# Decoder layer on eight cores: reordered first loads, DMA transposes in the last stage, split output stores, new priorities

## What was changed

Eight things change. The first constants (CPK) go ahead of x on the SyncE queue, and the other x pairs go ahead of most constants on the GpSimd queue, the fourth pair now among them. In the first four groups the mixer's norm is scaled on VectorE, not ScalarE. In stage C the norm (all tiles but the last two) and the embedding rows (all tiles) are turned by a DMA transpose on the SyncE queue. The gain of that norm is multiplied into the gate weights, once. The dependence tracker resolves 128 rows of a DRAM access, where it had a limit of 64. In the very last tile a multiplication goes from GpSimd to VectorE. The scheduler's model of loads and fill is altered. MOVES is replaced (about 110 lines of numbers, not shown).

```diff
-        return [... for (lo, hi) in _intervals(pairs)]
+        return [... for (lo, hi) in _intervals(pairs, 128)]
...
-                spare = s - max(free[e], WARM) - 0.9 - (4.0 if late is not None and late.dma else 0.0)
+                spare = s - max(free[e], ops[self.warm].fin + 1.0) - 0.9 - (4.0 if late is not None and late.dma else 0.0)
...
         memset("dve", ONEB[:], 1.0)
+        dma(CPK[:, 0:192], cpk[:, 0:192])
         load_x(GROUPS[0], one=True)
-        dma(CPK[:, 0:192], cpk[:, 0:192], eng="pool")
-        dma(rp, rpk[:, 0:2, :], eng="pool")
         dma(WU2[0].rearrange("p k n -> p (k n)"), w_u2[0], eng="pool")
-        load_x(GROUPS[1], eng="pool")
+        load_x(GROUPS[1], eng="pool", one=True)
         dma(WU2[1].rearrange("p k n -> p (k n)"), w_u2[1], eng="pool")
+        load_x(GROUPS[2], eng="pool", one=True)
+        load_x(GROUPS[3], eng="pool")
         dma(CPK[:, 192:512], cpk[:, 192:512], eng="pool")
         ws_load(0, BIG[0], "pool")
+        dma(rp, rpk[:, 0:2, :], eng="pool")
         dma(GROW, gln[0].partition_broadcast(128), eng="pool")
-        load_x(GROUPS[2], eng="pool")
         load_win("v")
...
-    def norm_T(g, so, hsrc, abf, dst, goff, junk=None):
+    def norm_T(g, so, hsrc, abf, dst, goff, junk=None, eng="act", xbar=False):
...
-            o_ = act(abf, hsrc, AF.Copy, scale=rs)
+            o_ = act(abf, hsrc, AF.Copy, scale=rs) if eng == "act" else ts("dve", abf, hsrc, rs, ALU.mult)
+            if xbar:
+                dma(dst, abf, transpose=True)
+                return o_
             p = psb("N")
             trs([... for kc in range(8)])
+            if goff is None:
+                cp("dve", dst, p.rearrange("p (k t) -> p k t", k=8))
+                return o_
...
-            norm_T(n, 36, hsl, ABC[par], A3T[par], G_PLE)
-            p = psb("N")
-            trs([(p[:, c * 128:(c + 1) * 128], PBF[par][:, c * 128:(c + 1) * 128], IDB[:]) for c in range(2)])
-            cp("act", PTT[par], p[:, 0:256].rearrange("p (k t) -> p k t", k=2))
+            dma(PTT[par], PBF[par], transpose=True)
+            norm_T(n, 36, hsl, ABC[par], A3T[par], None, xbar=not any(t is t_ for t_ in TG[-1]))
...
-                tt("pool", tc_[:, hi], hsl[:, hi], NF[:, hi], ALU.mult)
+                tt("dve", tc_[:, hi], hsl[:, hi], NF[:, hi], ALU.mult)
...
             if gi == 0:
+                P.tag = "V0"
+                thirds(rp[:, 0, :], BL[0:9, :], 58)
                 mix_consts(0, BIG[0], BIG[1][:, 0, :])
                 bias_rows(0, rp[:, 1, :])
-                load_x(GROUPS[3], nops[0][:1], "pool")
                 load_win("m", after=nops[0][:1])
...
                 dma(WP, w_pp, eng="pool")
+                for kc in range(8):
+                    ts("dve", WG[:, kc, :], WG[:, kc, :], GN[:, G_PLE + kc:G_PLE + kc + 1], ALU.mult)
```

More of the change, by code:

```diff
@@ L103, in regions @@
     if not ("SB" in tn or "PSum" in tn):
-        return [(name, 0, 1, (ap.offset + lo) * esz, (ap.offset + hi) * esz) for (lo, hi) in _intervals(pairs)]
+        return [(name, 0, 1, (ap.offset + lo) * esz, (ap.offset + hi) * esz) for (lo, hi) in _intervals(pairs, 128)]
     prow = 1
@@ L323 @@
 FILL = 0.22
-WARM, COLD = 6.6, 0.27
+COLD = 0.27
 LEAD = 1.0
@@ L546, in schedule @@
                 shared = min(max(dmaq[r] - d0, 0.0), took)
+                if o.tag == "start" and e == "sp":
+                    dmaq[r] = max(dmaq[r], d0) + took
+                    shared = 0.0
+                elif dmaq[r] > d0:
+                    dmaq[r] += shared
                 dmaq[q] = d0 + took + shared
-                if dmaq[r] > d0:
-                    dmaq[r] += shared
                 o.fin = dmaq[q] + 3.0
@@ L582 @@
 MOVES = """
[L583 to L597, removed]
@@ L598 @@
-#2700 -10  #2720 22.2  #2746 50  #2755 19.6  #2776 -12.3  #2802 59.8  #2830 6.7  #2860 33.6  #2868 35.4  #2884 51.5
-#2892 -24.3  #2914 2  #2932 -22.6  #2953 11.2  #2988 45.7  #2990 -31.2  #2996 13.6  #3012 -33.9  #3016 -75
-#3044 -15.7
+B0/pe 61.3  B0 -103  B1/dve -59.9  B1 84.4  B2/pe 5.2  B2/dve -40.4  B2 -32  B3/pe 4.8  B3 24.1  BN2 -438.9
+BN3 -33.9  BN4 -55.2  BN5/pe -19.1  C/pe 40.6  C/act 51.6  C/dve -76.4  C -22.4  G0/dve 6.2  G0 -68.6  G1/dve 36.8
+G1 -23.4  G3 -21.7  G4 -3.8  G5/dve -4.2  G5 -12.5  G6/dve 10.7  G6 -36.9  G8/act 11.3  G8/dve -9.8  G8 -3.6
@@ new lines @@
+M0/pe -15.6  M0 -21.4  M1/pe 2.8  M1/act 1.2  M1 -12.2  M2 -14.8  M3/pe 7.9  M3/dve 12.9  M3 4.7  M4/dve -6.8
+M4 42.6  M5 -71.6  M6/act 9.9  M7/pe 14.4  M7/act 8.1  M7/dve -1.6  M7 22.4  M8/pe 7.6  M8/act -6.7  M8/dve 1.1
+M8 0.4  N3 -33.4  N4/pe -45.9  N5/pe 16.9  P0/pe -11.1  P0 -52.2  P1/pe 3.6  P1/act -4.3  P1 -10.1  P2/pe 16
+P2 -19.1  P3/pe 8.3  P3 -25.5  P4/pe 15  P4/act 21.9  P4 -2.4  P5/pe 21.2  P6/pe 24.9  P6/act 7.4  P6 8.8  P7 35
+P8/pe -5.2  P8 64.8  SU/pe 2.6  SU 91.9  U3 15.3  U4 35.7  V0/dve -3  V0 -48.2  V1/pe -7  V1/dve 19.9  V1 -1
@@ new lines @@
+V2 -22.1  V3/pe -16.8  V3/dve 26  V3 27.1  V4/pe -14.6  V4 29.9  V5 -21.1  V6 67.1  V7 -22.3  V8/pe 6  V8 76.8
+#72 -7.2  #75 7.4  #144 -18  #153 8.8  #160 -6.8  #166 -11  #170 -10  #173 -4.8  #176 2.4  #184 6.7  #198 8
+#204 11.7  #210 9.2  #219 17  #222 5.8  #231 -4.5  #242 11.9  #270 24  #273 -10.6  #285 -14.1  #291 0.2  #295 3.9
+#298 5  #302 -4.3  #352 -16.1  #358 -9.9  #397 -2.2  #413 14.1  #416 21.9  #422 -9.9  #423 8.5  #424 5.1  #428 -3.2
+#441 15  #447 9.1  #457 20.2  #481 12  #484 -17  #486 -9.6  #488 -9.9  #493 -7.4  #499 -24.9  #501 0.5  #514 -3.9
@@ new lines @@
+#520 -18.1  #527 7.4  #533 15.5  #545 1.5  #556 -6.5  #573 -25.4  #582 9.6  #583 2.3  #585 8.4  #586 2.4  #588 -15.4
+#590 8.3  #592 -20.1  #599 11.2  #601 -9.1  #602 -6.6  #614 -5.9  #615 9.2  #623 -1.9  #630 -11.4  #633 -1
+#634 -5.1  #635 -23.9  #672 -2.9  #676 -0.1  #679 21.4  #682 18  #762 11.5  #763 22.2  #765 -13.4  #771 -4.7
+#782 -17.5  #785 12  #787 2.1  #790 -2.1  #805 8.6  #825 9.9  #837 9.5  #839 -9  #841 -7.7  #845 27.3  #855 23.4
+#856 10.9  #858 -1.7  #867 17.9  #921 -16.1  #930 19.2  #931 6.8  #934 -4  #937 -7.9  #940 -10.8  #950 7.3  #953 6.1
@@ new lines @@
+#960 15.4  #1024 -4  #1025 -1.6  #1069 -11.4  #1072 7.8  #1073 17.2  #1076 19.7  #1078 -1.1  #1080 7.9  #1088 -3.2
+#1101 -5.2  #1105 6.6  #1107 -2.3  #1108 -2.8  #1118 6.9  #1141 14.6  #1199 -14.2  #1205 -1.4  #1207 -1.9
+#1213 -5.7  #1219 -10.9  #1227 -6.4  #1228 6.1  #1231 14.8  #1247 -6.3  #1249 36.1  #1255 3.6  #1267 20.6  #1268 -22
+#1285 -27.7  #1288 -12.1  #1340 -5.8  #1342 4.1  #1345 -3.2  #1357 -7.5  #1361 7.8  #1364 -5.7  #1380 14.7
+#1384 19.9  #1390 -5.5  #1402 5.2  #1407 -3.2  #1409 -1.6  #1410 4.4  #1416 6.3  #1419 -3.7  #1420 19.9  #1421 10.1
@@ new lines @@
+#1425 -9.9  #1434 -9.7  #1436 13  #1447 7.7  #1449 4.6  #1450 4  #1453 16.1  #1456 -6.9  #1466 -21.1  #1467 13.8
+#1470 12.7  #1472 4.5  #1489 18.7  #1494 -7.8  #1499 12.9  #1516 12  #1520 4.2  #1529 8.4  #1530 19.3  #1532 -30.6
+#1535 -6.1  #1540 -15.3  #1560 -13.5  #1576 3.6  #1665 22.2  #1667 -11.9  #1713 39  #1923 15.5  #1974 -35.2
+#2058 39.4  #2312 51.9  #2362 12.5  #2386 -28.7  #2416 -73.6  #2437 23.7  #2526 29.5  #2574 47.1  #2578 32.2
+#2598 44.9  #2600 58.1  #2616 16.7  #2642 -20.8  #2648 -1.1  #2660 36.7  #2680 -61.1  #2700 -87.4  #2738 42.8
@@ L601 @@
+#2849 45.1  #2902 29.1  #2945 -10.9  #2976 -42.6  #2980 -33.5  #2998 8.3  #3043 108.5  #3064 -150.5
 """
@@ L733, in dma @@
             run = min(list(out.ap)[-1][1], list(in_.ap)[-1][1]) * 4
+            if "transpose" in kw:
+                nb = run = 2048
             o = P.add(eng, (out, in_, kw), [in_], [out], 0.9 if eng == "pool" else 0.06, dma=True, nbytes=nb,
                       after=after)
-            o.rate = 330e3 if run >= 4096 and _dsize(out.dtype) == 2 else 350e3 if run >= 8192 else 335e3 if run >= 4096 else 280e3 if run >= 2048 else 230e3 if run >= 512 else 160e3 if run >= 256 else 60e3 if run >= 128 else 10e3
+            o.rate = nb / 1.2 if "transpose" in kw else 330e3 if run >= 4096 and _dsize(out.dtype) == 2 else 350e3 if run >= 8192 else 335e3 if run >= 4096 else 280e3 if run >= 2048 else 230e3 if run >= 512 else 160e3 if run >= 256 else 60e3 if run >= 128 else 10e3
             return o
@@ L936, in load_x @@
                 for j in range(2):
-                    dma(AR[:, o_ + DM * j:o_ + DM * (j + 1)], xp[t["i"] // 2][:, DM * j:DM * (j + 1)], eng)
+                    q = dma(AR[:, o_ + DM * j:o_ + DM * (j + 1)], xp[t["i"] // 2][:, DM * j:DM * (j + 1)], eng)
+                    q.rate = min(q.rate, 250e3 if eng == "sp" else 1e9)
                 return
@@ L958, in build @@
         memset("dve", ONEB[:], 1.0)
+        dma(CPK[:, 0:192], cpk[:, 0:192])
         load_x(GROUPS[0], one=True)
-        dma(CPK[:, 0:192], cpk[:, 0:192], eng="pool")
-        dma(rp, rpk[:, 0:2, :], eng="pool")
         dma(WU2[0].rearrange("p k n -> p (k n)"), w_u2[0], eng="pool")
-        load_x(GROUPS[1], eng="pool")
+        load_x(GROUPS[1], eng="pool", one=True)
```

(14 more changed lines are left out.)

## The computation

```python
h = h + concat(y_gm, y_ml) @ w_out                  # mixer; a = rmsnorm(h) @ w_in feeds both head groups
f = rmsnorm(h, norm_ffn) @ w_up
h = h + square(relu(f)) @ w_down
gate = sigmoid(rmsnorm(h, norm_ple) @ w_ple_gate)   # stage C: 1024 x 1024
h = h + gate * (pe @ w_ple_proj)                    # stage C: 256 x 1024
y = rmsnorm(h, norm_final)
```

## Baseline

| | us |
|---|---|
| time, median of 3 | 901.56 (901.2 to 902.24) |
| the profiled execution's own time | 901.72 |
| its span on the slowest core | 899.8 |
| TensorE busy | 868.9 (97%) |
| VectorE busy | 547.4 (61%) |
| ScalarE busy | 409.6 (46%) |
| GpSimd busy | 201.4 (22%) |
| y_p stores, issue to landing, median | 2.6 |

### One profiled run, no edit

How to read it: one execution, slowest core, us unless ns; L and a number is a source line. 1 busy time by engine, 2 the same in 40 slices (tenths; PEclk the granted TensorE clock), 3 DMA queues, 4 the chain that set the end, 5 groups by cost and what they waited for, 6 DMA issues and landing times.

```text
span 899.8 us, 17270 instructions; the slowest of 8 cores (894.2 to 899.8 us)
## 1 busy us (share of the span) xinstructions
PE 868.9 (97%) x5908; PEld 531.4 (59%) x5982; DVE 547.4 (61%) x1087; ACT 409.6 (46%) x795; POOL 201.4 (22%) x313
## 2 busy tenths in 40 slices
PE   5899999999999999999999999999999999999994
PEld 2568676688767665655555556555556545555552
DVE  5747787755886767654444455554554456657666
ACT  4676567766577563832111112211112444445453
POOL 5244234521333333300000001110100121122122
PEclk9999999999999999999999999999999999999998
DMA  9996221142002549820290012870106310111111
GB/s 176 211 184 102 95 95 48 72 114 41 2 1 48 94 83 184 180 71 1 32 157 0 23 49 65 153 135 25 53 31 87 60 59 30 66 58 60 48 71 70
DMA packets 25623, 70.57 MB, mean 78 GB/s; under 512 B 2284, under 2 KB 4480, under 8 KB 24002
## 3 DMA queue, kind: packets, MB, share of 16 engines
q0 software_dynamic: 13680, 33.86, 23.2%
q1 hardware_dynamic: 11858, 35.62, 11.6%
HBM read 81.23 MB, written 18.12 MB: 110 GB/s over the span
## 4 chain that ended last, share of the span: by engine, by line
PE 94%; DMA 2%; issue 1%; POOL 1%; DVE 0%; ACT 0%; another core or an unknown queue 0%; POOLq 0%; DVEq 0%; ACTq 0%
PE pb L252 94%; DMA AR<-xp 2%; ACT AR L252 0%; POOL AR L276 0%; DVE AR L252 0%; POOL SMALL L252 0%; POOL CPK L276 0%; DVE SMALL L252 0%; POOLq L283 0%; DVEq L235 0%; POOLq L235 0%; ACTq L235 0%; POOLq L614 0%
## 5 line engine op out<-in xcount | busy, mean ns | idle before, releaser
L252 PE MATMUL pb<-AR 128*128 128x512 bf16 (+4 forms) x5206 | 834.1, 318 | 6.6 <-DVE AR L252 1.2
L252 PEld LDWEIGHTS pb<-AR 128*128 128x128 bf16 x5280 | 486.0, 98 | 323.8 <-issue 7.8
L252 ACT ACTIVATE AR<-pb 128x384 f32<-128x384 f32 (+7 forms) x373 | 178.1, 489 | 370.0 <-PE pb L252 300.0
L252 DVE TENSOR_TENSOR AR<-AR,pb 128x512 f32<-128x512 f32 (+3 forms) x226 | 132.9, 592 | 132.7 <-PE pb L252 131.8
L252 DVE TENSOR_TENSOR AR<-AR 128x384 bf16<-128x384 f32 (+6 forms) x256 | 130.4, 511 | 100.5 <-ACT AR L252 96.6
L252 ACT ACTIVATE AR<-AR 128x128 f32<-128x128 f32 (+6 forms) x172 | 110.2, 676 | 70.0 <-DVE AR L252 53.2
L252 DVE TENSOR_TENSOR AR<-pb,CPK 128x1024 bf16<-128x1024 bf16 (+2 forms) x69 | 73.1, 1073 | 16.8 <-PE pb L252 15.7
L252 ACT ACTIVATE AR<-AR,SMALL 128x1024 bf16<-128x1024 f32 (+1 forms) x69 | 71.9, 1054 | 19.4 <-POOL SMALL L252 13.5
L252 POOL TENSOR_TENSOR SMALL<-SMALL,NEGH 128x1 f32<-128x1 f32 (+1 forms) x102 | 69.6, 686 | 37.7 <-DVE SMALL L252 25.0
L252 POOL TENSOR_SCALAR SMALL<-SMALL 128x1 f32<-128x1 f32 x84 | 23.8, 284 | 209.3 <-ACT AR L252 172.2
L252 DVE TENSOR_TENSOR AR<-pb,AR 128x512 bf16<-128x512 f32 (+3 forms) x86 | 47.8, 580 | 24.1 <-PE pb L252 23.1
(11 more groups left out here) (70 smaller groups left out, 194.0 us busy)
## 6 DMA issues: line engine op xcount, KB each, us to landing
AR<-w_up POOLq DMA_DIRECT2D x8, 1024.0 KB, 12.1
AR<-w_down POOLq DMA_DIRECT2D x8, 1024.0 KB, 13.9
y_p<-AR SPq DMA_DIRECT2D x15, 512.0 KB, 2.6
hscr<-AR SPq DMA_DIRECT2D x8, 512.0 KB, 2.7
AR<-xp SPq DMA_DIRECT2D x4, 1024.0 KB, 5.4
AR<-hscr SPq DMA_DIRECT2D x8, 512.0 KB, 12.7
AR<-sC SPq DMA_DIRECT2D x8, 512.0 KB, 7.3
o_Cs<-AR SPq DMA_DIRECT2D x8, 512.0 KB, 3.1
```

The source lines that it names most:

```text
L252: ins = getattr(e, name)(**kw)
```

## On the chip

The edit saved 0.77% of the run time.

The changed kernel takes 895.15 us (median of 4, 893.34 to 895.17) against 901.63 us for the kernel before in the same runs: a ratio of 0.9923, with a 95% interval of 0.9905 to 0.994. It is 6.5 us faster. The forecast was 14.5 us: 895.15 lies in the range that was given (880 to 897), but 8.0 us of the gain that was counted are missing.

What follows compares the result with a forecast made beforehand. TensorE, busy for 97% of the span, was taken to bound the kernel. Gains of 10 us (transposes), 2.5 us (start) and 2 us (tail) sum to 14.5 us, so 887 us, range 880 to 897.

Steps and rivals of the forecast that it cites:

- TensorE sets the time, and transposes taken off it are gained: Last 220 us: 154 of 170 transposes leave TensorE, 12.8 us of busy time, counted as 10 us because of overlap.
- VectorE and ScalarE lose work there too, which isn't on the path: Last 220 us: the work these two engines lose with the transposes is off the path; no gain counted.
- Start, 2.5 us: First 45 us: constants ahead of x and scaling on VectorE bring work forward about 3.5 us; load-bound, so 2.5 counted.
- Tail, 2 us: After the last norm: two half stores in series, each about 2.6 us, overlap once independent, which gives 2 us.
- DMA transposes that land late, the feared other way: Last stage: gate matmuls wait 1 us for each of 17 tiles, taking back 17 us; chance of slower 0.08.

## Looking back

### Why the prediction was partly wrong

The forecast added 10 us for transposes taken off TensorE, 2.5 us for an earlier start and 2 us for a shorter tail. Two steps failed: it held that what happens on VectorE in the last stage is not on the path, and that the start would come forward. The main cause of the gain is the 154 transposes that left TensorE in the last stage: with them back (and the old priorities of that stage) the kernel took 899.86 us, against 890.93 us for the same kernel with DMA transposes and no gain multiplications, 8.9 us. The main cause of what is missing is a new wait that the change itself brought: VectorE stood up to 6.2 us for the gate weights. With the same eight multiplications later in VectorE's order the kernel took 890.82 us, 9.9 us less than the kernel before beside it (900.69 us), instead of 6.5 us less (895.15 against 901.63): the wait takes 3.4 us. About as much, 3.4 us, is missing at the start and in what the sum did not name.

- **TensorE sets the time, and transposes taken off it are gained: right.** The sum took 10 us, between the 12.8 us of the busy row and what overlap leaves. Measured were 8.9 us, 58 ns for each transposition. The 83 ns that busy time over count gives is too much, because the end of each short run of transposes overlaps with the next matmuls: in the trace before, the matmuls behind a run of eight start 0.44 us after that run began, 55 ns each. The Trainium skill ("VectorE: DVE Perf Modes", The three transpose paths) gives 390 ns for a 128x128 transposition on TensorE and 1309 ns through the DMA. Neither is what this kernel pays: 58 ns in a stream of matmuls, and for the DMA 1.2 us of SyncE to issue one and 3.1 us to its landing (medians), and TensorE had no wait for them.
- **"VectorE and ScalarE lose work there too, which isn't on the path": this step failed, and it is the costliest.** The change also gives VectorE eight multiplications that read the gate weights, 2 MB that are loaded when a quarter of the MLP's weights is finished with. The load took 24.2 us from issue to landing on the slowest core. VectorE works in order, so the MLP's squarings and additions behind the first multiplication waited with it for 6.20 us, then 3.25 us for the work. TensorE ran out of input for 3.04 us up to 724.42 us, and after it the granted clock was 0.50 from 725.0 to 728.4 us. On that core the stretch from the first to the last of the MLP's 384-column matmuls took 518.6 us, against 513.5 without the multiplications. An engine with 39% idle time can still be on the path at one instruction. The forecast counted VectorE's work and not the wait in its queue. The Trainium skill ("DMA: Bandwidth & Descriptors", Rules for kernel authors) says to issue a DMA early, compute, and wait for it late; the runs agree, with 3.4 us between the early and the late place of the same wait.
- **The slowest core sets the time: not priced.** Two of eight cores in the profiled execution had a wait of 0.7 us or none at the multiplications, and spans of 885.9 and 886.7 us. Core 3 waited 6.2 us and had 893.6 us. Of the 7.7 us between it and the fastest core, 5.1 lie in the MLP stretch and 2.5 at the start.
- **Start, 2.5 us: failed.** The sum counted on the first projection matmul coming about 3.5 us sooner. It came later, at 21.1 us (median of the cores), before at 18.3. The identity is ready at 5.72 us instead of 9.50, but the second half of the first x pair reached ScalarE at 13.54 us instead of 8.87 on the slowest cores; with the old loads put back it was 8.74, so the new loads do this. TensorE fills longer and then waits: up to 60 us on the two slowest cores, idle time fell from 14.3 us to 9.6, while fill grew from 8.7 us to 16.4. The value weights, too, landed later on the slowest core, at 37.0 us instead of 33.8. The median core reached the MLP at 311.4 us, before at 311.1, although the new loads alone save 2.8 us there: with the old loads under the new order it was 314.2.
- **The clock at the start: not priced.** On six of eight cores TensorE stood for 3.1 to 4.6 us ahead of the first transposes, and the granted clock was 0.50 for 3.4 or 6.8 us after or within that wait; nine fill matmuls then took 3.60 us on the slowest core, and the projection came at 20.7 to 22.5 us. On the two others it stood for 2.5 us and kept the full clock; the nine took 2.10 us on core 1, and the projection came at 19.1 and 19.4. From the first projection to the MLP all eight took the same 290.3 to 291.4 us. The kernel before took 289.6 to 294.4 for it, the 1.0 us of matmuls included that now stand behind that mark. What the longer fill and the lower clock cost in the time was not tried apart.
- **Tail, 2 us: right.** From the last matmul to the end it is 9.5 us, where it was 11.4. Of these 1.9 us, 1.4 are the overlap of the two half stores: with the old limit of the dependence tracker the last norm was followed by 4.4 to 4.6 us, without by 3.0 to 3.4.
- **DMA transposes that land late, the feared other way: did not happen.** With all of them in place and the multiplications out, TensorE had no wait between 680 and 866 us.

The sum closes, because its last term is what the others leave. Without the wait the change brings 9.9 us: 8.9 from the transposes, 1.9 from the tail, and -0.9 from all the rest (9.9 - 8.9 - 1.9), where 2.5 were counted for the start. Of the 8.0 us between 14.5 and 6.5, 3.4 are the wait for the gate weights, 3.4 the start and the rest (2.5 + 0.9), 1.1 the transposes and 0.1 the tail.

### What to carry to other kernels

Work taken off a saturated engine comes back at its price in the stream, so take that from how far the next matmul starts behind the run and not from busy time over count. When a change gives an engine an instruction that reads a fresh load, look up the load's landing time on the slowest core, and what stands behind that instruction in the same queue: the queue waits, however idle the engine is on average. Place such an instruction as late as its reader allows; here a later place for the same work brought 3.4 us. Work that starts an engine sooner is worth nothing while the data it needs come later: look at the first matmul of real work, not at the first fill.

### What was not expected of the hardware

- One load of 2 MB, issued at 677.7 to 681.5 us on all cores, landed after 18.0 us on one core and 24.2 us on another of the same execution.
- A TensorE wait of 3.04 us on core 3 was followed by a fall to the lower of the clock's two levels (1.2 of 2.4 GHz, granted clock 0.50 from 725.0 to 728.4 us), so that it cost about 5 us. Cores whose wait there was 1.0 to 2.0 us kept the full clock.
- SyncE needed about the same 1.2 us to issue a DMA transposition of 128x1024 as of 128x256 elements; the 21 of 32 on core 3 whose landing the trace has landed 2.3 to 3.9 us after their issue.
